# An eight-core decoder step: cache fetch and row turns of the attention, and joins of the first feed-forward layer, in another order

**Profile.** The page is one execution under the profiler, slowest core; times in us unless marked ns, Lnnn a source line. Parts: engine busy times, 40 slices in busy tenths (PEclk is TensorE's granted clock), DMA queues, the critical chain, the costliest instruction groups (busy, mean ns, idle before and its releaser), DMA issues. The chain is left out here.

```text
span 1534.6 us, 22258 instructions; the slowest of 8 cores (1508.6 to 1534.6 us)
## 1 busy us (share of the span) xinstructions
PE 1440.1 (94%) x8956; PEld 1366.2 (89%) x8956; DVE 769.7 (50%) x1207; ACT 463.1 (30%) x774; POOL 535.6 (35%) x328
## 2 busy tenths in 40 slices
PE   6999999899868999999999999999998869899998
PEld 5999999899768999999999999999987654568998
DVE  5598986317687453554535545354466342202112
ACT  6344325423452223132131321313233322211101
POOL 4479942504335325243352533425235020000000
PEclk8999999899989999999999999999999978788999
DMA  6101110300222111111111112111430363028790
GB/s 185 56 28 56 42 55 1 103 11 1 69 111 69 39 45 56 42 54 37 63 56 42 42 42 70 56 42 41 103 104 15 91 211 132 0 58 272 256 300 36
DMA packets 123426, 118.59 MB, mean 77 GB/s; under 512 B 7032, under 2 KB 113365, under 8 KB 122813
## 3 DMA queue, kind: packets, MB, share of 16 engines
q1 hardware_dynamic: 122749, 107.71, 23.1%
q0 software_dynamic: 432, 5.24, 1.0%
q10 hardware_dynamic: 144, 4.21, 0.7%
HBM read 110.95 MB, written 6.20 MB: 76 GB/s over the span
## 5 line engine op out<-in xcount | busy, mean ns | idle before, releaser
L1704 POOL TENSOR_TENSOR weight_sum<-w_raw,weight_sum 128x512 fp32r<-128x512 f32 x80 | 106.1, 1327 | 311.2 <-ACT weight_sum L1591 311.2
L63 PE MATMUL proj<-operand_hi,w_hi 128*128 128x340 f32 (+1 forms) x480 | 156.3, 326 | 4.6 <-POOL operand_lo L738 4.6
L64 PE MATMUL proj<-operand_lo,w_hi 128*128 128x340 f32 (+1 forms) x480 | 155.3, 324 | 0.0
L65 PE MATMUL proj<-operand_hi,w_lo 128*128 128x340 f32 (+1 forms) x480 | 155.2, 323 | 0.0
L329 POOL TENSOR_TENSOR w_lo<-w_raw,w_hi 128x1024 fp32r<-128x1024 f32 x42 | 108.0, 2572 | 69.8 <-ACT w_hi L324 69.8
L1704 POOL TENSOR_TENSOR w_lo<-w_raw,w_hi 128x512 fp32r<-128x512 f32 x80 | 107.7, 1353 | 65.9 <-ACT w_hi L1591 65.9
L816 DVE SCALAR_TENSOR_TENSOR tap_sum<-a_prompt,taps,tap_sum 128x1024 f32<-128x1024 f32 x89 | 114.8, 1290 | 3.1
L1437 PE MATMUL gate_bank<-operand_hi,w_lo 128*128 128x348 f32 (+1 forms) x320 | 102.4, 320 | 0.0
L1436 PE MATMUL gate_bank<-operand_lo,w_hi 128*128 128x348 f32 (+1 forms) x320 | 102.3, 320 | 0.0
L1435 PE MATMUL gate_bank<-operand_hi,w_hi 128*128 128x348 f32 (+1 forms) x320 | 102.2, 319 | 0.0
L1879 DVE TENSOR_TENSOR summed<-summed,down_bank 128x340 f32<-128x340 f32 (+1 forms) x152 | 76.0, 506 | 49.0 <-PE down_bank L65 49.0
(11 more groups left out here) (504 smaller groups left out, 4023.3 us busy)
## 6 DMA issues: line engine op xcount, KB each, us to landing
w_raw<-in_w_ffn_gate SPq DMA_DIRECT2D x22, 512.0 KB, 4.4
w_raw<-in_w_ffn_up SPq DMA_DIRECT2D x22, 512.0 KB, 4.3
w_raw<-in_w_ffn_down SPq DMA_DIRECT2D x22, 512.0 KB, 5.0
w_gate<-in_w_ffn_gate SPq DMA_DIRECT2D x11, 1024.0 KB, 7.2
w_up<-in_w_ffn_up SPq DMA_DIRECT2D x11, 1024.0 KB, 10.2
w_down<-in_w_ffn_down SPq DMA_DIRECT2D x11, 1024.0 KB, 12.1
w_raw<-in_w_in_conv SPq DMA_DIRECT2D x20, 512.0 KB, 3.8
residual_spill<-residual ACTq DMA_DIRECT2D x1, 4112.0 KB, 13.9
```

The lines of the kernel that those rows point to most:

```text
L63: pe.matmul(out, w_hi(k), x_hi(k), start=(k == 0), stop=False)
L64: pe.matmul(out, w_hi(k), x_lo(k), start=False, stop=False)
L65: mm = pe.matmul(out, w_lo(k), x_hi(k), start=False, stop=(k == chunks - 1))
L1704: pool.tensor_tensor(lo, raw_part(part, f), hi.bitcast(F32), ALU.subtract).then_inc(part_lo, 1)
```

**Old kernel.**

| what | value |
|---|---|
| median time, all executions | 1524.58 us |
| the profiled execution: its time, its span | 1536.36 us, 1534.6 us |
| spans of the 8 cores | 1508.6 to 1534.6 us |
| granted TensorE clock of the cores (mean, share of full) | 0.953 to 0.975 |
| TensorE busy | 1440.1 us, 94% |
| VectorE, ScalarE, GpSimd busy | 50%, 30%, 35% |
| 1220 to 1240 us: TensorE busy, granted clock, DMA share | 12.93 us, 0.89, 0.56 |
| 1240 to 1250 us | 8.88 us, 0.71, 0.55 |
| 1250 to 1260 us | 2.64 us, 0.68, 1.03 |
| 1260 to 1270 us | 7.50 us, 0.62, 0.96 |
| 1270 to 1280 us | 9.85 us, 0.81, 1.00 |
| 1290 to 1300 us | 9.68 us, 0.81, 0.00 |

**Reference program.**

```python
def swiglu_ffn(h, wg, wu, wd):
    return (jax.nn.silu(h @ wg) * (h @ wu)) @ wd

def mla_project(h, pos, w_in, qg, w_uq, kvg, w_uk):
    B, S, _ = h.shape
    u = h @ w_in
    cq, ckv, kr = jnp.split(u, [Q_LORA, Q_LORA + KV_LORA], axis=-1)
    q = (rmsnorm(cq, qg) @ w_uq).reshape(B, S, N_HEADS, QK_NOPE + QK_ROPE)
    q_nope, q_rope = q[..., :QK_NOPE], rope(q[..., QK_NOPE:], pos)
    c_kv = rmsnorm(ckv, kvg)
    k_rope = rope(kr, pos)
    q_lat = jnp.einsum('bshn,lhn->bshl', q_nope, w_uk)
    return q_lat, q_rope, c_kv, k_rope

def mla_attend(q_lat, q_rope, c_kv, k_rope, q_pos, k_pos):
    s = (jnp.einsum('bqhl,bkl->bhqk', q_lat, c_kv)
         + jnp.einsum('bqhr,bkr->bhqk', q_rope, k_rope)).astype(jnp.float32) * SM_SCALE
    mask = k_pos[None, :] <= q_pos[:, None]
    s = jnp.where(mask[None, None], s, -jnp.inf)
    p = jax.nn.softmax(s, axis=-1).astype(c_kv.dtype)
    return jnp.einsum('bhqk,bkl->bqhl', p, c_kv)
...
            ql_p, qr_p, c_p, r_p = mla_project(hp, pos_p, *prm)
            op = mla_output(attend_prompt(ql_p, qr_p, c_p, r_p), w_uv[j], w_o_mla[j])
            ql_s, qr_s, c_s, r_s = mla_project(hs, pos_s, *prm)
            past_c = cache_kv_latent[j, page_table].reshape(Bs, past_len, KV_LORA).astype(c_s.dtype)
            past_r = cache_k_rope[j, page_table].reshape(Bs, past_len, QK_ROPE).astype(r_s.dtype)
```

**Change tried.** In the attention stage the rope tables, the rotated key's two products and the squares of the norms leave the cache buffers for others; the first and third fetch are issued once the run numbers are set, the second behind the query products. VectorE scales all three key norms before it waits for the rope tables. TensorE forms the latent queries ahead of turning rows, and turns rows behind the first two scores; the turns of cached keys come one or two places later. ScalarE loads its exponential table ahead of the row copies. In the first feed-forward, the first pair's down tiles of the late group come last, the late group's low half is made anew behind the tenth add instead of ahead of the next weight sums, and in even blocks C12 is joined before the first product with the gate.

```diff
@@ -1241,7 +1241,8 @@
 
         return hidden_groups(f) if f % 2 else (G0, G1, LATE_GROUP)
 
-    down_tiles = [(q, m, g) for q in range(FFN_PAIRS - 1) for m in range(DC) for g in range(G)]
+    down_tiles = [(0, m, g) for m in range(DC) for g in (G0, G1)] + [(0, m, LATE_GROUP) for m in range(DC)]
+    down_tiles += [(q, m, g) for q in range(1, FFN_PAIRS - 1) for m in range(DC) for g in range(G)]
     down_tiles += [(FFN_PAIRS - 1, m, g) for g in range(G) for m in range(DC)]
     down_at = {x: n for n, x in enumerate(down_tiles)}
     LAST_DOWN = (FFN_PAIRS - 1) * DC * G
@@ -1871,7 +1872,8 @@
 
                     norm.wait_group(dve, g)
                     dve.wait_ge(sum_lo, len(TOKEN_SUMS))
-                    dve.wait_ge(again_lo, 2)
+                    if g == LATE_GROUP:
+                        dve.wait_ge(again_lo, 2)
                     dve.tensor_copy(out, part).then_inc(down_added, 1)
                 else:
 
@@ -1924,8 +1926,6 @@
             for f in range(FIRST_UNIT, LAST_UNIT):
                 for what in ("U2", "U3", "W", "C22", "C21"):
                     join(what, f)
-                if f == FIRST_UNIT:
-                    late_again()
                 for part in ("S1", "S3"):
                     sum_weights(part, f + 1)
                 if f > FIRST_UNIT:
@@ -1942,10 +1942,12 @@
                     sum_weights("S4", f + 1)
                 else:
                     join("C11", f)
+                    join("C12", f)
                     multiply(f, G0)
-                    join("C12", f)
                     for n in range(DC * G):
                         add((f // 2 - 1) * DC * G + n)
+                        if f == FIRST_UNIT and n == 9:
+                            late_again()
                         if n == 1:
                             multiply(f, G1)
...
-        cos, sin, by_cos = (k.cache[0][:, j * TOKENS:(j + 1) * TOKENS] for j in range(3))
-        by_sin, squares = k.cache[1][:, 0:TOKENS], [k.cache[1][:, TOKENS + g * LC * GW:TOKENS + (g + 1) * LC * GW] for g in range(GROUPS)]
+        s_scores, s_probs = sb("s_scores", [P, KEYS + SAMPLE])[:], sb("s_probs", [P, KEYS + SAMPLE])[:]
+        later = own.o_lat[:].rearrange("p l h n -> p (l h n)")
+        cos, sin, by_cos, by_sin = later[:, 0:TOKENS], later[:, TOKENS:2 * TOKENS], s_probs, s_scores
+        later = own.w_uv[:].rearrange("p l n -> p (l n)")
+        squares = [later[:, 0:LC * GW], later[:, LC * GW:2 * LC * GW], sb("key_squares", [P, LC * GW])[:]]
         pages, offset, new_empty = sb("pages", [P, 1], I32), sb("run_offset", [P, 3]), sem("s_new_empty")
+        primer = sb("exponential_primer", [P, 1])
         key_norms = [Norm(nc, ctx, c, f"keys{g}", [(g, "plain", c.acc, LC, ROW_KVN, k.latent)],
...
+        ids_set = sem("run_ids_set")
...
-        s_scores, s_probs = sb("s_scores", [P, KEYS + SAMPLE])[:], sb("s_probs", [P, KEYS + SAMPLE])[:]
@@ -2078,8 +2084,8 @@
             items += [(("nope", h), "act") for h in range(first, first + HEADS // 2)]
             items += [(("rope", p), "act") for p in range(first // 2, first // 2 + HEADS // 4)]
         items += [(("swap", p), "dve") for p in range(HEADS // 2)]
+        items += [(("latent", h), ("act", "dve")[h % 2]) for h in range(HEADS)]
         items += [(("rows", i), "act") for i in range(QT // 2)] + [(("new_rows", 0), "act")]
-        items += [(("latent", h), ("act", "dve")[h % 2]) for h in range(HEADS)]
         items += [(("key_rows", 0), "act"), (("new_key_rows", 0), "act")]
         item_at = {x: n for n, (x, _) in enumerate(items)}
 
@@ -2100,7 +2106,7 @@
         def prob_uses(g):
             return [(("probs", n), "act") for n in of_tile[g]]
 
-        uses = key_uses(0) + prob_uses(0) + key_uses(1) + prob_uses(1) + key_uses(2) + prob_uses(2) + key_uses(3) + prob_uses(3)
+        uses = prob_uses(0) + key_uses(0) + prob_uses(1) + key_uses(1) + key_uses(2) + prob_uses(2) + key_uses(3) + prob_uses(3)
         uses += [(("new_scores",), "dve")] + prob_uses(4) + [(("spread",), "dve")] + prob_uses(5)
         uses += [(("s_probs", 0), "act"), (("s_probs", 1), "dve"), (("new_probs",), "dve")] + prob_uses(6) + prob_uses(7) + [(("s_out",), "dve")]
         use_at = {x: n for n, (x, _) in enumerate(uses)}
...
+            sp.wait_ge(scored, 1)
             sp.dma_start(own.w_uv[:], t["w_uv"].rearrange("l (k p) h n -> p (l k) (h n)", p=P)).then_inc(own.w_uv_landed, 16)
-            sp.wait_ge(scored, 1)
...
             def turn_rows(i):
                 b = start_item(("rows", i))
-                if i == 0:
-                    for norm in key_norms:
-                        pe.wait_ge(norm.scaled, 1)
...
             def turn_key_rows():
                 b = start_item(("key_rows", 0))
-                pe.wait_ge(key_set, 1)
...
-            for i in range(QT // 2):
-                turn_rows(i)
-            turn_new_rows()
             for h in range(HEADS):
                 latent(h)
-            turn_key_rows()
...
             for h in (HEADS - 2, HEADS - 1):
                 pe.wait_ge(*kept_by(("latent", h)))
-            pe.wait_ge(*kept_by(("new_key_rows", 0)))
+            for norm in key_norms:
+                pe.wait_ge(norm.scaled, 1)
+            pe.wait_ge(key_set, 1)
             pe.wait_ge(rope_set, 3)
             scores(0)
             scores(1)
-            turn_keys(0)
+            for i in range(QT // 2):
+                turn_rows(i)
+            turn_new_rows()
+            turn_key_rows()
+            pe.wait_ge(*kept_by(("new_key_rows", 0)))
             turn_probs(0)
             scores(2)
             attend(0)
-            turn_keys(1)
-            score_keys(0)
+            turn_keys(0)
             turn_probs(1)
             scores(3)
             attend(1)
             turn_out(0)
+            turn_keys(1)
+            score_keys(0)
             turn_keys(2)
             score_keys(1)
             turn_probs(2)
@@ -2403,8 +2408,8 @@
             turn_out(2)
             scores(5)
             turn_probs(4)
+            scores(6)
             spread_max()
-            scores(6)
             attend(4)
...
+            def exponential(g):
...
-            for i in range(QT // 2):
-                act.copy(k.rows[:, 2 * i:2 * i + 2, :].rearrange("p a d -> p (a d)"), item(("rows", i))).then_inc(kept["act"], 1)
-            act.copy(k.new_rows[:], item(("new_rows", 0))[0:SAMPLE, 0:KV_LORA]).then_inc(kept["act"], 1)
             for h in range(0, HEADS, 2):
                 both = item(("latent", h))[:, 0:LC * OWN_TOKENS].rearrange("p (l n) -> p l n", l=LC)
                 act.copy(k.q_lat[:, :, :, h, :], both[:, :, 0:OWN].rearrange("p l (g q) -> p l g q", g=QT))
                 act.copy(k.q_lat_s[:, :, h, :], both[:, :, OWN:]).then_inc(kept["act"], 1)
+            act.activation(primer[:], c.eps[:, 0:1], ACT.Exp)
+            for i in range(QT // 2):
+                act.copy(k.rows[:, 2 * i:2 * i + 2, :].rearrange("p a d -> p (a d)"), item(("rows", i))).then_inc(kept["act"], 1)
+                if i == 1:
+                    exponential(0)
+            act.copy(k.new_rows[:], item(("new_rows", 0))[0:SAMPLE, 0:KV_LORA]).then_inc(kept["act"], 1)
             act.copy(key_rows[:, 0:QT, :].rearrange("p a d -> p (a d)"), item(("key_rows", 0))).then_inc(kept["act"], 1)
...
-            exponential(0)
-            keep_keys(0)
             exponential(1)
             keep_probs(0)
+            exponential(2)
+            keep_keys(0)
+            keep_probs(1)
+            exponential(3)
+            keep_out(0)
             keep_keys(1)
-            exponential(2)
-            keep_probs(1)
-            keep_out(0)
-            exponential(3)
             keep_keys(2)
             keep_probs(2)
-            pool.memset(s_scores[:, KEYS:KEYS + SAMPLE], NEG).then_inc(new_empty, 1)
             pool.tensor_copy(own.y[:], own.y_kept).then_inc(y_kept, 1)
...
+            def fetch(n):
+                dst, src = ((k.cache[0], half_runs(t)), (k.cache[1], half_runs(t)),
+                            (k.cache_rope, t["cache_k_rope"].rearrange("l n (r s) d -> (l n r) (s d)", s=RUN)))[n]
+                pool.indirect_dma_start(dst[:], None, src, bass.IndirectOffsetOnAxis(ap=k.run_ids[:, n:n + 1], axis=0)
...
+
+            pool.wait_ge(ids_set, 3)
+            fetch(0)
+            fetch(2)
             pool.wait_ge(rope_consts, 32)
             pool.tensor_tensor(by_cos, raw, cos, ALU.mult).then_inc(cos_set, 1)
             pool.wait_ge(own_consts, 32)
             for p in range(HEADS // 2):
                 pool.wait_ge(*kept_by(("rope", p)))
                 pool.tensor_tensor(q_by_cos[:, p, :], q_raw[:, p, :], own_cos[:], ALU.mult).then_inc(q_cos_set, 1)
-
+            fetch(1)
             pool.wait_ge(key_set, 1)
-            for n, (dst, src) in enumerate(((k.cache[0], half_runs(t)), (k.cache[1], half_runs(t)),
```

(31 more changed lines are left out.)

**Outcome.** The edit saved 1.4% of the run time.

| | median of the executions | ratio to before, 95% interval |
|---|---|---|
| before | 1524.51 us | |
| the change | 1499.32 us (1495.65 to 1507.99) | 0.9856 [0.9822, 0.9890] |
| the change again, on another chip | 1533.75 us beside 1555.65 us of before | 0.9862 [0.9842, 0.9882] |

Executions in which the cores of a die ran several per cent longer at a lower clock are left out of the ratios, and those with a core under a mean clock of 0.9 also out of the counts of cores further down.

A forecast was written before the change was run, and what follows sets the result against it. TensorE, 94% busy, was taken to bound the kernel, so time returns only where it stands still or runs at a low clock. Terms 9.5 + 1.5 + 1 = 12 us gave 1512.5 us, range 1506 to 1520.

The forecast's parts named there:

- The waits in the attention: Second layer's attention: of waits of 9.1 us for cached keys and 3.5 us for turning latent rows, 9.5 us counted as gained.
- the early fetch would be there in time: Second layer's attention: two fetches go out near 1231, and the cached keys have landed once the row turns are done.
- The first scores: Second layer's attention: they start near 1243.5 instead of 1250.51.
- the rope chain would still hold them: Second layer's attention: GpSimd's product, now behind two fetch issues, still holds the first scores, so only 9.5 us are gained.
- The turns of rows and key rows behind the first two scores: Second layer's attention: the row turns, some 5.5 us, move behind the first scores, and cached keys land by then.
- The clock in the attention: Second layer's attention: 1.5 us more gained because the granted clock no longer sinks in the gap.
- 0.68 and 0.62: Second layer's attention: granted clocks in the table of stretches, cited for the clock sinking in the gap, worth 1.5 us.
- The feed-forward: First feed-forward layer: a low half of 4.53 us leaves VectorE's queue ahead of the joins; 1 us net gained.
- the weight sums would wait for GpSimd until 481.09 us anyway: First feed-forward layer: this lets TensorE's wait of 4.01 us shrink only by about 1.2 us.
- The loss behind the moved low half: First feed-forward layer: the low half falls between adds, where three banks cover most of it; 1 to 2 us lost.
- The tenths expected of earlier joins in later pairs: First feed-forward layer: earlier joins give some tenths of a us in later pairs.
- The strongest way to the other side: Moved low half starves TensorE some 3 us, early fetches delay rope chain and constants, first scores no earlier: 1528 us.

**Why the prediction was wrong.**

The direction was right and the size was not: 12 us were forecast, with a range of 1506 to 1520 us, and the kernel came to 1499.32 us, a ratio of 0.9856 [0.9822, 0.9890], 22 us. The main cause of the outcome is the attention stage of the second layer. With the cache fetch issued at 1230.33 us instead of 1241.62 and the first scores at 1241.79 us instead of 1250.51, the stage fell from 137.8 to 122.7 us on cores that were not held at about 0.8 of full clock there. On another chip it fell from 139.8 to 122.7 us, where the feed-forward part alone gave 4.2 us and the whole change 21.5 us.

1. The waits in the attention, forecast at 9.5 us: about right. TensorE's idle time in the stage went from 19.9 to 9.4 us between two cores of equal clock, 10.5 us, and from 24.5 to 12.1 us, 12.4 us, on the core whose rows the forecast used. The reading that the early fetch would be there in time held: the wait of 5.6 to 9.1 us for cached keys was gone. The first scores came at 1241.79 us where I had put them at 1243.5 (1250.51 before, on the same core). That the rope chain would still hold them was wrong: with the norms out of its way on VectorE the chain was done at 1236.6 us instead of 1241.3, in spite of the two fetch issues ahead of it, and the last wait before the scores, 0.64 us, was for a copy of latent queries. The turns of rows and key rows behind the first two scores, sized at some 5.5 us, took 2.8 us. I left out a wait of 2.6 us for the copy of turned probabilities ahead of the spread maximum, which also went, and the many waits of about 1 us that came in exchange; the two nearly cancel. Of the parts, the early fetch alone made the stage 7.5 us shorter, the new order with a late fetch 2.2 us, both 15: in the new order a late fetch was waited for 11.07 us, as nothing was left to do in its shadow.

2. The clock in the attention, forecast at 1.5 us: the first term that was mis-sized. The same 586 matmuls took 116.0 us at a mean clock of 0.92 before and 110.6 us at 0.99 after, so 5.4 us between these two cores, and 4.3 us in the medians of all cores that are comparable. With the old order and the wait for cached keys filled by extra products, the stage's own matmuls took 110.9 us on a core with a mean clock of 0.98, so this is clock and not order. I had counted only the dip behind the long wait. The wait for latent rows made one of its own (0.75 from 1230 to 1240 us and 0.91 behind it, on a core that waited 4.7 us), and the slower turns lay between the two. In these dips the granted clock was at the lower of its two levels (1.2 GHz, 0.50 of full): on core 4 of the kernel before it was 1.00 from 1246 to 1252 us and 0.50 from 1253 to 1258. The Trainium skill, "TensorE: Matmul & The Clock Gate", section "Loop structure matters more than you think", describes a DMA wait of 8 us in a loop, by which the clock drops to half and the matmul behind it runs cold. With the fetch made late the trace agrees: 0.50 from 1248 to 1253 us, inside an 11 us wait, the 16 turns right behind it took 3.49 us where 8 take 1.04 us at full clock, and 1.00 from 1260 us on.

3. The feed-forward, forecast at 1 us: the second mis-sized term. With this part alone the kernel took 0.9973 [0.9961, 0.9985] of the time before, 4.2 us of 1555.65, and 3.2 us of it show in the trace between the first join of the first pair and that of the next block. The step that failed was that the weight sums would wait for GpSimd until 481.09 us anyway, so that TensorE's wait would shrink by about 1.2 us only. GpSimd was late because of the very work that moved: two of its subtractions took 5.25 us beside VectorE's low half and 2.54 us without it. So the join C12 came 3.85 us sooner, 2.7 us by GpSimd and 1.2 us by its new place in the queue, which is about all that I had counted. The loss behind the moved low half, put at 1 to 2 us, was 1.68 us. How much of this reaches the attention varies more than its size: from the kernels with the old feed-forward to that with the new one and the late fetch, on one chip, the attention starts 5.3 us sooner (1214.3 and 1209.0 us in the medians of cores at full clock), but on the chip of the result only 0.4 us sooner (1213.2 and 1212.8), as the time up to the first join, which the change leaves alone, was 1.4 us longer there. The tenths expected of earlier joins in later pairs do not show.

4. The terms together, as measured: 15 to 17 us in the attention and 3 to 4 us in the feed-forward, against 11 and 1. That is 18 to 21 of the 22 us.

5. What the forecast did not see at all is the stretches of about 160 us at 0.81 of full clock. They took two pairs of cores of the profiled kernel before through the attention (153.6 to 157.8 us instead of 137.8, and 164 instead of 159.6 us in the last stage) and a third pair through the feed-forward. In six of seven further executions of the kernel before on one chip the slowest core belonged to a pair with a low mean clock. The clocks that the forecast took from the table of stretches, 0.68 and 0.62, were those of a core that was in such a stretch: it stood at 0.81 from about 1250 us, before its wait for cached keys began at 1253.14 us. So that wait did not start it, and two runs say the same: one with an 11 us wait had no such stretch, and one with the wait filled had one. Whether the change makes them rarer stays open. Kernels with the changed feed-forward had 2 low pairs of 28, kernels without it 27 of 80, which points to the feed-forward's 4 us standstill; but the profiles show such stretches starting elsewhere too: in the attention 3 to 6 us after the clock had recovered from the wait for latent rows, which the change removes and no run removes alone, and near 390 us in the changed kernel. And the chip on which the count was to be repeated had no pair with a high mean clock to compare with. They are not needed for the gain: that chip gave the same ratio.

The strongest way to the other side, fetches that delay the rope chain and a TensorE starved by the moved low half, at 1528 us, did not occur: the chain's last product, the rotated key, was set 4.7 us sooner, and the low half cost 1.68 us.

**What to carry to other kernels.**

Read TensorE's idle time and its busy time in a stage apart: when a wait goes, the matmuls around it can get faster too, here by 5.4 us beside 10.5. Before calling an engine's release fixed, ask what ran beside it on another engine: with a VectorE subtraction moved away, two subtractions of GpSimd took 2.54 instead of 5.25 us. And where the slowest of eight cores counts, compare stages on cores of equal clock first, since a profile of the slowest core shows its clock's history as much as the kernel.

**What was not expected of the hardware.**

A pair of cores can stand at 0.81 of full clock for about 160 us of nearly unbroken matmuls while the other pair of the same die stands at 1.00: cores 0 and 1 did so from 491 to 654 us of the kernel before. 128 matmuls of one line took 17.59 us at 0.81 and 14.64 us at 1.00. On another chip 0.81 came in many shorter pieces, of 58 us at most, on every core (core 2 of the kernel with the changed feed-forward alone: 0.94 from 1448 to 1453 us, 0.81 from 1454 to 1511, 1.00 from 1513 on, and TensorE busy throughout). 0.81 lies between the two levels of 1.2 and 2.4 GHz. The Trainium skill, "TensorE: Matmul & The Clock Gate", Part 1, section "Seeing it yourself", names a third state of 13/16 (81.2 %) by a current limiter that takes a whole die and holds while the load lasts. The level agrees with 0.81, but in the profiled executions of the kernel before and the changed one it held single pairs, and it ended under unbroken load: core 0 was busy 20.00 of 20.00 us at 0.81 and, later, at 1.00.
